# Hybrid decoder layer on eight cores: fused state recurrence, samples' convolution on TensorE, y in 64-column tiles

### What does this kernel compute?

```python
ext = jnp.concatenate([conv0, xbc], axis=1)
conv = conv_b + sum(ext[:, k:k + l] * conv_w[k] for k in range(CONV_W))   # 4 taps
xbc = jax.nn.silu(conv)
...
w_in = cb[..., None] * decay * dt[:, :, None]
y_diag = jnp.einsum('bcqsgr,bcsgrp->bcqgrp', w_in, x)
st = jnp.einsum('bcsgn,bcsgrp->bcgrpn', Bm, xw)
chunk_decay = jnp.exp(a_cs[:, :, -1])
def step(h, inp):
    d, s = inp
    return d[..., None, None] * h + s, h
...
y = y + d_skip * xs
y = y * jax.nn.silu(z)
y = _rmsnorm(y per group of 256 channels)
```

### Which lines change?

Four things. The recurrence's multiplication (128x256) and addition (128x256) become one multiply-add per head (128x64), in chunk order. The samples' convolution leaves VectorE and ScalarE for TensorE: 4 tiles x 4 taps with the diagonal weights that the prompt units use, fed from a bf16 copy; GpSimd copies the three past columns, ScalarE the new ones. For y, x in token-major form has no zero halves any more: the two heads of a pair write partitions 0 to 63 and 64 to 127 in place of adding two zero-padded products. And TensorE's norm sum moves from ahead of projection tile 4 to behind it.

```diff
 def mixer(sb):                     # TensorE
-            if u2:
-                group_norm(u2, k.narrow)
-            if s3:
-                group_norm(s3, k.narrow if i < 18 else (7,))
             if s1:
                 y_state(s1, 0)
             if s2:
                 y_state(s2, 2)
             if un:
-                proj(un, (4, 5))
+                proj(un, (4,))
+            if u2:
+                group_norm(u2, k.narrow)
+            if s3:
+                group_norm(s3, k.narrow if i < 18 else (7,))
+            if un:
+                proj(un, (5,))
...
             if un:
                 conv(un)
+            if s0:
+                conv_s(s0)
...
+    def conv_s(un):
+        u = un.u
+        p = k.take(pe, ('conv', u), k.dense)
+        pe.wait_ge(act_done, ('pre', u, 2))
+        pe.wait_ge(pool_done, ('past', un.g))
+        for j in range(4):
+            seqs = k.pre16_s[:, j, :].rearrange("p (b t) -> p b t", t=11)
+            for tap in range(4):
+                i = mm(p[:, j * 128:(j + 1) * 128], k.DG[:, tap * 4 + j, :], seqs[:, :, tap:tap + 8], tap == 0, tap == 3)
+        i.then_inc(mm_done.up(('conv', u)), 1)
...
 def y_sum(un):
-                    i = mm(p[:, cs], k.x_tm[:, c * 2 + pr, 2 * ee:2 * ee + 2, :], k.W[:, 2 * pr + ee, cs], ee == 0, ee == 1)
+                    i = mm(p[64 * ee:64 * ee + 64, cs], k.x_tm[:, c * 2 + pr, ee, :], k.W[:, 2 * pr + ee, cs])
...
 def silu_x(un):                    # ScalarE, the samples' branch
-            act.wait_ge(dve_done, ('cv', u))
+            act.wait_ge(mm_done, ('conv', u))
...
-            e.activation(k.xcs[un.g % 2][:, :, :], k.cv[:, :, :], AF.Silu).then_inc(act_done.up(('xc', u)), 1)
+            for j in range(4):
+                bcol = VC['conv_b'] + un.idx[j]
+                i = e.activation(k.xcs[un.g % 2][:, j, :], k.of(('conv', u))[:, j * 128:(j + 1) * 128], AF.Silu, bias=k.vec[:, bcol:bcol + 1])
+            i.then_inc(act_done.up(('xc', u), ('out', ('conv', u))), 1)
...
 def states(un):                    # VectorE
-            e.tensor_tensor(dst.rearrange("p (h d) -> p h d", h=4), src.rearrange("p (h d) -> p h d", h=4),
-                            cd[:, 4 * g:4 * g + 4, un.part.c0 + c].unsqueeze(2).to_broadcast([128, 4, 64]), ALU.mult).then_inc(dve_done.up(('Sd', u, c)), 1)
             dve.wait_ge(mm_done, ('dS', u, c // 2 * 2))
-            dve.wait_ge(dve_done, ('Sd', u, c))
-            e.tensor_tensor(dst, dst, k.of(('dS', u, c // 2 * 2))[:, c % 2 * 256:(c % 2 + 1) * 256], ALU.add).then_inc(
-                dve_done.up(('S', u, c), *([('out', ('dS', u, c - 1))] if c % 2 else [])), 1)
+            dS = k.of(('dS', u, c // 2 * 2))
+            for r in range(4):
+                cols = slice(r * 64, (r + 1) * 64)
+                if c:
+                    dve.wait_ge(dve_done, ('Sh', u, c - 1, r))
+                elif un.p or s:
+                    dve.wait_ge(dve_done, ('Sh', (s, g, 0) if un.p else (0, g, 1), 3, r))
+                e.scalar_tensor_tensor(dst[:, cols], src[:, cols], cd[:, 4 * g + r, un.part.c0 + c:un.part.c0 + c + 1],
+                                       dS[:, c % 2 * 256 + r * 64:c % 2 * 256 + (r + 1) * 64], ALU.mult, ALU.add).then_inc(
+                    dve_done.up(('Sh', u, c, r), *([('S', u, c)] + ([('out', ('dS', u, c - 1))] if c % 2 else []) if r == 3 else [])), 1)
...
-    def conv(un):                   # VectorE, the samples' convolution
-        for tap in range(1, 4):
-            for j in range(4):
-                e.scalar_tensor_tensor(cv, pview(j, tap, tap + 8), wcol, cv, ALU.mult, ALU.add)
```

More of the change, by code:

```diff
@@ L247, in __init__ @@
         self.S = sb("S", [128, 8, 256])
-        self.x_tms = sb("x_tms", [128, 2, 4, 64], BF16); self.lbs = sb("lbs", [128, 4, 128])
+        self.x_tms = sb("x_tms", [128, 2, 2, 64], BF16); self.lbs = sb("lbs", [128, 4, 128])
         self.tail16 = sb("tail16", [128, 8, 4, 3], BF16); self.ctail = sb("ctail", [128, 32, 3]); self.ptail = sb("ptail", [128, 8, 15])
         self.xn = sb("xn", [128, 8, NT], BF16)
+        self.pre16_s = sb("pre16_s", [128, 4, 176], BF16)
         wsl = [sb("wsl%d" % i, [128, 8, 512], BF16) for i in range(4)]
@@ L280, in __init__ @@
         self.xc = [carve(BT + i * 4096, [4, 512], BF16) for i in range(2)]
-        self.x_tm = carve(R, [8, 4, 64], BF16); self.B_tm = carve(R + 4096, [4, 128], BF16)
+        self.x_tm = carve(R, [8, 2, 64], BF16); self.B_tm = carve(R + 4096, [4, 128], BF16)
         self.W = carve(R + 5120, [4, 512], BF16); self.yoe = carve(R + 9216, [2, 512])
@@ L296, in __init__ @@
         self.xws = carve(A + 36096, [256], BF16); self.y2s = carve(BT + 12288, [2, 128]); self.B_tms = carve(BT + 13312, [1, 128], BF16)
-        self.cv = self.lbs
         self.rx = carve(B, [512]); self.ax = carve(B + 2048, [512]); self.ex = carve(B + 4096, [512]); self.dt = carve(B + 6144, [512])
@@ L353, in of @@
         return self.bank[self.at_bank[name]]
-def head_halves(t):
-    return t[:, :, 0:4:3, :]
 def pe_program(k, e):
@@ L560, in y_sum_s @@
             for ee in range(2):
-                i = mm(p[:, pr * 128:(pr + 1) * 128], k.x_tms[:, pr, 2 * ee:2 * ee + 2, :], k.Ws[:, 2 * pr + ee, :], ee == 0, ee == 1)
+                i = mm(p[64 * ee:64 * ee + 64, pr * 128:(pr + 1) * 128], k.x_tms[:, pr, ee, :], k.Ws[:, 2 * pr + ee, :])
         i.then_inc(mm_done.up(('yw', u)), 1)
@@ L861, in pre @@
             act.wait_ge(k.cst0_in, ('cst0', un.g))
-            e.copy(k.pre_s[:, j:j + 2, :].rearrange("p j (b t) -> p j b t", t=11)[:, :, :, 3:11],
-                   k.of(('proj', u, j))[:, 0:256].rearrange("p (j b t) -> p j b t", j=2, t=8)).then_inc(act_done.up(('pre', u, j), ('out', ('proj', u, j))), 1)
+            if un.g:
+                act.wait_ge(mm_done, ('conv', (1, un.g - 1, 2)))
+            p = k.of(('proj', u, j))[:, 0:256].rearrange("p (j b t) -> p j b t", j=2, t=8)
+            e.copy(k.pre_s[:, j:j + 2, :].rearrange("p j (b t) -> p j b t", t=11)[:, :, :, 3:11], p)
+            e.copy(k.pre16_s[:, j:j + 2, :].rearrange("p j (b t) -> p j b t", t=11)[:, :, :, 3:11], p).then_inc(act_done.up(('pre', u, j), ('out', ('proj', u, j))), 1)
             return
@@ L889, in to_tokens @@
         act.wait_ge(mm_done, ('x_tm', u))
-        act.wait_ge(pool_done, ('pads', un.sb.s))
-        e.copy(head_halves(k.x_tm[:, :]), k.of(('x_tm', u))[:, :].bitcast(BF16)[:, 0:1024].rearrange("p (c e d) -> p c e d", c=8, e=2)).then_inc(
+        e.copy(k.x_tm[:, :, :, :], k.of(('x_tm', u))[:, :].bitcast(BF16)[:, 0:1024].rearrange("p (c e d) -> p c e d", c=8, e=2)).then_inc(
             act_done.up(('x_tm', u)), 1)
@@ L900, in to_tokens_s @@
         pb = k.of(('turn', u))[:, :].bitcast(BF16)
-        e.copy(head_halves(k.x_tms[:, :]), pb[:, 0:256].rearrange("p (c e d) -> p c e d", c=2, e=2)).then_inc(act_done.up(('x_tm', u)), 1)
+        e.copy(k.x_tms[:, :, :, :], pb[:, 0:256].rearrange("p (c e d) -> p c e d", c=2, e=2)).then_inc(act_done.up(('x_tm', u)), 1)
         if un.g:
@@ L1064, in mixer @@
                 pre(s0, (2, 3))
-                conv_first(s0)
             if i == 0:
@@ L1409, in sample_states @@
                 dve_done.up(('S0', g, q), ('out', ('dS', u, q, b))), 1)
-    def conv(un):
[L1412 to L1416, removed]
-        for tap in range(1, 4):
[L1418 to L1423, removed]
     def views(sb, t, lo, hi):
@@ L1532, in mixer @@
                 sample_states(s2, 2)
-            if s0:
-                conv(s0)
             if i == 17 and sb.first:
@@ L1674, in diag @@
             pool.wait_ge(mm_done, ('conv', b, 3))
+        if sb.s and g:
+            pool.wait_ge(mm_done, ('conv', (1, g - 1, 2)))
         col = VC['conv_w'] + g * 16
@@ L1695, in tails, with past @@
             e.tensor_copy(k.pre16[:, :, 0:3], k.tail16[:, g, :, :]).then_inc(pool_done.up(('pretail', u)), 1)
+    def past(un):
+        pool.wait_ge(k.cst0_in, ('cst0', un.g))
+        if un.g:
+            pool.wait_ge(mm_done, ('conv', (1, un.g - 1, 2)))
+        old, new = [t[:, :, :].rearrange("p j (b t) -> p j b t", t=11) for t in (k.pre_s, k.pre16_s)]
+        for j in range(4):
+            i = e.tensor_copy(new[:, j, :, 0:3], old[:, j, :, 0:3])
+        i.then_inc(pool_done.up(('past', un.g)), 1)
     def pair_sel(sb, g):
@@ L1708, in lbm @@
         if un.sample:
-            pool.wait_ge(act_done, ('xc', u))
+            if g:
+                pool.wait_ge(act_done, ('dec', (1, g - 1, 2)))
             e.tensor_tensor(k.lbs[:, :, :], k.fars[:, :].unsqueeze(1).to_broadcast([128, 4, 128]),
@@ L1768, in mixer @@
             pool.wait_ge(mm_done, ('plg', 0, 7, 1))
-        e.memset(k.x_tm[:, :, :, :], 0.0).then_inc(pool_done.up(('pads', s)), 1)
-        if s:
-            e.memset(k.x_tms[:, :, :, :], 0.0).then_inc(pool_done.up(('pads', s)), 1)
         tails(units[0])
@@ L1783, in mixer @@
                 tails(un)
+            if s0:
+                past(s0)
             if i == 16 and s == 0:
@@ L1915, in s0_load @@
```

(4 more changed lines are left out.)

### What did one profiled run look like?

The page is one execution under the profiler, slowest core; times in us unless marked ns, Lnnn a source line. Parts: engine busy times, 40 slices in busy tenths (PEclk is TensorE's granted clock), DMA queues, the critical chain, the costliest instruction groups (busy, mean ns, idle before and its releaser), DMA issues.

```text
span 2424.6 us, 37500 instructions; the slowest of 8 cores (2414.3 to 2424.6 us)
## 1 busy us (share of the span) xinstructions
PE 2255.8 (93%) x13042; PEld 1117.9 (46%) x13042; DVE 1132.6 (47%) x1900; ACT 965.8 (40%) x1721; POOL 660.4 (27%) x635
## 2 busy tenths in 40 slices
PE   6999999998999999999999988888886999999996
PEld 2444444444444444434555444554543555455553
DVE  2121477777722412145221468888886522422134
ACT  3110477888321311144110366677672311311124
POOL 2001145554210000022001137677663100000003
PEclk9999899999999999999999989999997999999998
DMA  9756423342675644566634616777767664543422
GB/s 157 99 65 75 92 27 45 36 53 36 79 90 119 104 71 68 89 138 157 121 49 65 124 54 134 152 150 145 151 158 141 102 114 75 82 70 53 71 44 79
DMA packets 246694, 226.39 MB, mean 93 GB/s; under 512 B 50832, under 2 KB 213104, under 8 KB 246384
## 3 DMA queue, kind: packets, MB, share of 16 engines
q0 software_dynamic: 207248, 139.78, 43.6%
q1 hardware_dynamic: 39264, 84.22, 11.1%
HBM read 323.58 MB, written 40.15 MB: 150 GB/s over the span
## 4 chain that ended last, share of the span: by engine, by line
PE 79%; DVE 8%; ACT 6%; issue 5%; DMA 1%; POOL 1%; SPq 0%; DVEq 0%; ACTq 0%; POOLq 0%
PE bank L368 78%; ACT sb_arena L960 1%; ACT sb_arena L932 1%; DVE sb_xn L1210 1%; DVE sb_arena L1394 1%; DMA sb_arena<-xT 1%; DVE sb_arena L1210 1%; ACT sb_arena L797 1%; ACT sb_arena L894 1%; POOL sb_arena L1724 1%; DMA sb_arena<-pool 0%; SPq L1907 0%; DVE sb_arena L1286 0%; DVE sb_arena L1398 0%; DVE sb_arena L1372 0%
## 5 line engine op out<-in xcount | busy, mean ns | idle before, releaser
L368 PE MATMUL bank<-sb_xn,sb_wsl 128*128 128x512 bf16 (+1 forms) x5232 | 1041.1, 355 | 42.6 <-DVE sb_arena L1408 23.9
L368 PEld LDWEIGHTS bank<-sb_xn,sb_wsl 128*128 128x128 bf16 x5232 | 477.4, 100 | 554.9 <-issue 91.3
L368 PE MATMUL bank<-sb_arena 128*128 128x512 bf16 (+5 forms) x3432 | 532.8, 303 | 33.5 <-DVE sb_arena L1604 6.9
L368 PE MATMUL bank<-sb_arena,sb_wsl 128*128 128x512 bf16 (+1 forms) x2096 | 406.0, 349 | 1.1 <-DVE sb_arena L1604 0.9
L368 PEld LDWEIGHTS bank<-sb_arena 128*128 128x128 bf16 (+1 forms) x3432 | 273.5, 99 | 262.6 <-issue 59.9
L1220 DVE TENSOR_TENSOR sb_arena<-bank,sb_arena 128x512 bf16<-128x512 f32 (+1 forms) x220 | 134.2, 611 | 479.0 <-PE bank L368 476.5
L818 ACT ACTIVATE sb_arena<-bank 128x512 f32<-128x512 f32 (+1 forms) x220 | 116.8, 533 | 504.9 <-PE bank L368 474.2
L368 PEld LDWEIGHTS bank<-sb_arena,sb_wsl 128*128 128x128 bf16 x2096 | 190.6, 99 | 200.6 <-issue 3.6
L368 PE MATMUL bank<-sb_xn,sb_arena 128*128 128x512 bf16 (+1 forms) x1168 | 224.6, 348 | 1.9 <-DVE sb_xn L1210 1.8
L797 ACT ACTIVATE sb_arena<-sb_arena 128x512 bf16<-128x512 f32 (+1 forms) x200 | 100.3, 556 | 286.2 <-DVE sb_arena L1232 219.5
L1232 DVE SCALAR_TENSOR_TENSOR sb_arena<-bank,sb_arena 128x512 f32<-128x512 f32 (+1 forms) x80 | 48.9, 611 | 245.1 <-PE bank L368 245.1
(11 more groups left out here) (154 smaller groups left out, 1982.3 us busy)
## 6 DMA issues: line engine op xcount, KB each, us to landing
sb_wsl<-w_gu POOLq DMA_DIRECT2D x25, 1024.0 KB, 16.7
sb_wsl<-w_in POOLq DMA_DIRECT2D x48, 512.0 KB, 12.8
sb_arena<-ssm SPq DMA_DIRECT2D x32, 512.0 KB, 7.0
o_ssm_s<-sb_arena SPq DMA_DIRECT2D x32, 512.0 KB, 5.5
sb_arena<-w_gu POOLq DMA_DIRECT2D x13, 1024.0 KB, 14.6
sb_wsl<-w_d POOLq DMA_DIRECT2D x9, 1024.0 KB, 12.5
sb_wsl<-w_in POOLq DMA_DIRECT2D x32, 256.0 KB, 12.6
hscr<-sb_arena SPq DMA_DIRECT2D x4, 2048.0 KB, 10.5
```

What stands on the lines that cost most here:

```text
L368: return e.matmul(out, l, r, start=start, stop=stop)
```

### How long did it take before?

| what | value |
|---|---|
| time, median of 3 runs | 2428.2 us (2426.79 to 2430.48) |
| the profiled execution | 2426.18 us, span of the slowest core 2424.6 us |
| PE busy | 2255.8 us (93%) |
| DVE busy | 1132.6 us (47%) |
| ACT busy | 965.8 us (40%) |
| POOL busy | 660.4 us (27%) |
| first mixer, 290 to 725 us: PE, DVE, ACT, POOL busy | 410.22, 299.49, 286.21, 190.28 us |
| second mixer, 1420 to 1860 us: PE, DVE, ACT, POOL busy | 368.26, 352.60, 290.41, 291.96 us |
| one stage with a projection of samples, 1641 to 1668 us | 22.39, 23.87, 19.18, 17.40 us |
| the stage after it, 1668 to 1694 us | 22.56, 21.10, 19.60, 21.56 us |

### What was predicted before the run?

The prediction took TensorE in the second mixer to wait for VectorE's long queue. Its terms, -28 + 7 - 5 - 1 = -27 us, gave 2401 us, range 2384 to 2419.

### Faster or slower?

The kernel now needs 0.69% less time.

The changed kernel took 2413.3 us (median) against 2428.2 us; the ratio is 0.9931 (95% interval 0.9918 to 0.9945), which is 17 us less.

The account below looks back on a forecast made before the run.

Parts of the forecast that it names:

- 28 us of regained waits: Second mixer: of TensorE's 38.0 us of waits on two VectorE releases (25.4 and 12.6 us), 28 us are regained.
- 7 us of new matmuls: TensorE: 8 x 16 more matmuls of 128 columns, at most 9.9 us, next to full tiles rather 7.
- 5 us from overlapping tiles: y matmuls, both mixers: two 64-column tiles save up to 20 us if they overlap, otherwise nothing; 5 taken.
- 1 us in the first mixer: First mixer, where TensorE is busy 410 of 435 us: about 1 us of gain expected.
- what bounds the second mixer: Second mixer: TensorE waits for VectorE, whose long queue is busy 45 us in one pair of stages (27 + 26 us).
- the size of the recurrence: VectorE's recurrence: sixteen operations on 64 columns at 0.2 us, 3.2 us in all, 1.4 us less per unit.
- the next limit: Second mixer: GpSimd and ScalarE, busy 39 us in the same stage pair, will hold the next waits.
- the later norm sum as a gain: Second mixer: the norm's sum one tile (1.9 us) later covers most of the 12.6 us wait at L1372.
- the strongest way to a slower kernel: Later norm sum frees banks of projections 4 and 5 later; convolution waits 1 us in 32 stages: 2453 us; slower 0.07.
- the convolution's share: Second mixer: the samples' convolution leaves VectorE's queue, 3.23 us in a stage pair.

### Why was the prediction right in direction and too high in size?

The forecast was 2401 us (2384 to 2419), from 28 us of regained waits, 7 us of new matmuls, 5 us from overlapping tiles and 1 us in the first mixer. Measured were 2413.3 us against 2428.2, ratio 0.9931 (0.9918 to 0.9945).

**The main cause of the gain is the fused recurrence.** Alone in the kernel before it gave a ratio of 0.9917 (0.9901 to 0.9932), 20 us; with it alone taken out of the changed kernel the ratio was 0.9992 (0.9961 to 1.0024). It runs right ahead of the operation with which VectorE releases a bank that TensorE wants for its next projection. It shrank from 4.61 to 3.15 us per unit, and TensorE's waits on that release went from 25.4 to 14.8 us with the fused recurrence alone and to 3.3 us in the changed kernel. That it is the place and not the load was shown by leaving the recurrence slow and moving it behind the release: the wait fell from 23.0 to 1.0 us and the ratio to 0.9935.

**Right: what bounds the second mixer, and the size of the recurrence.** It was said that TensorE waits there for VectorE, and that sixteen operations on 64 columns would take 3.2 us per unit; they took 3.15. What was not seen is that this step alone would give the whole gain.

**Right: where the gain would be.** The first mixer was to give 1 us and gave 1.4; six stage pairs of the second gave 13.7.

**Wrong: "I take 28 of the 38 us as regained".** TensorE had waited 38 us for two releases of VectorE: the samples' state additions (25.4 us) and the last product of W, the weights of y (12.6 us). These two waits did fall, by 33 us together. But the sum of all of TensorE's waits in the stretch went only from 77.3 to 63.5 us, 13.8 us, half of what was counted. The waits that grew are on releases of ScalarE: its copies of projections 2 and 3 (1.2 us of waits before, 12.6 after), the copies of the last tokens ahead of them (0.6, 5.1) and the silu of z (none, 6.8). The prediction named ScalarE and GpSimd as the next limit, by their busy time, and priced it with a share of the waits; what had to be read was the time at which ScalarE reaches those copies, behind the exponentials of the decay and the squares of y. Moving the copies ahead of the squares took that wait to 4.0 us and a stage pair from 51.3 to 49.3 us, and the whole to 2405.8 us, ratio 0.9911 (0.9894 to 0.9927). It was not the shorter list of VectorE that called these waits up: with the fused recurrence alone, and with everything but the later norm sum, the wait on the copies stayed at 1.2 us. The later norm sum did, as the next step tells. Without it the waits fell by 19.6 us, still short of 28: 10.7 of the 12.6 us on the last product of W were back.

**Wrong: the later norm sum as a gain.** The change has TensorE form the norm's sum one projection tile later. It was to cover most of the 12.6 us on the last product of W. It did (1.6 us left), and cost more elsewhere: the matmuls that moved up to its place wait for ScalarE's copies, and the logarithm and exponential of the norm end later, with the silu of z behind them, whose bank TensorE wants. With the sum alone put back to its earlier place the kernel took 2406.4 us, ratio 0.9914 (0.9899 to 0.9929); all waits of the stretch were 57.7 us, not 63.5. Its interval and that of the changed kernel just overlap, and the trace has the same sign: 50.6 us per stage pair against 51.3. This is the mechanism that the prediction gave as the strongest way to a slower kernel, at a fraction of its price.

**Wrong: the convolution's share.** It was the larger part of the time taken from VectorE, 3.2 us of a stage pair. On TensorE it costs 9.3 us of busy time; 7 were counted, less than the 9.9 us that its row gave (0.077 us each), with no row for the difference. Put back alone on VectorE and ScalarE, the waits on two VectorE operations rise from 9.2 to 23.6 us, some on ScalarE fall, and the ratio is 0.9942 (0.9928 to 0.9955). It pays for itself; the 3 us beyond that are not clear of noise. In VectorE's list it had stood behind the state additions of its stage, where the recurrence stood ahead; that this is why its 3.2 us weighed so little is likely and was not tried by itself.

**Too high: the 64-column tiles.** 5 us were counted for an overlap. No run had the tiles alone. But in the first mixer there are no samples to convolve, and there the kernel with the fused recurrence alone needs 19.66 us for a stage and the one with the tiles besides (and with the norm's sum in its old place) 19.56, with the same wait of 0.9 us in each stage: 0.10 us for sixteen matmuls, an estimated 3 us over 30 stages. At full overlap half of the sixteen, at 0.077 us each (37.0 us for 481), would have gone, 0.6 us. Four such matmuls of the samples, from the first start to that of the next operation, took 0.27 us before (1675.44 to 1675.71) and 0.30 us after (1667.55 to 1667.85). The Trainium skill, page "TensorEngine Tiling (Array Packing)", section "Theoretical Speedup", gives up to 2x for a dimension of 64 or less; this pair of tiles, each with weights of its own and only 128 columns to stream, came nowhere near that.

**Not in the sum: the clock.** Over six stage pairs of the second mixer TensorE of the slowest core was busy 281.2 us before and 278.5 us after, though it had the convolution's matmuls to do as well. Its granted clock was 0.91 of full speed in the first of these pairs before and 0.97 after, 0.96 and 0.98 in the five that follow (on most cores 0.97 and 1.00, then 0.97 and 0.98). That covered what the convolution cost, and it is luck as far as the forecast goes: no term stood for it. A part of the main cause came this way too. With the recurrence alone fused, where TensorE does the same matmuls as before, one core gained 13.1 us over the six pairs, 8.8 us of it idle time and 4.4 us busy time, at a clock of 0.98 in place of 0.97. The clock alone is not the cause: with the recurrence alone put back it was 0.98 in the five pairs as well, and each took 53.1 us in place of 51.3. What raised it stays open.

### What carries over to other kernels?

Count what stands in an engine's list ahead of the release that another engine waits for. Here 1.46 us per unit taken out ahead of it was worth 20 us of the kernel, and leaving the slow operations as they were but moving them behind it gave back 14 us. Work that moves to the bound engine has to be paid there: 3.2 us per sample unit taken off VectorE cost 9.3 us on TensorE and came out even. Before a wait is counted as regained, look up when the next bank in the ring is released and by whom; here 33 us of waits went and 23 us came up on three releases of ScalarE. When a set of changes comes out ahead, take each out once, and try the strongest alone: here one of four gave all of it, and another most likely took some back.

### What did the runs show of the hardware?

Sixteen multiply-adds on 64 columns (3.15 us) were shorter than eight operations on 256 columns (4.61 us). On VectorE an operation took 0.20 us at 64 columns (eight in 1.61 us) and 0.27 us at 128 (twelve in 3.23 us) where none waits for the one right before it: about 1 ns per column and 0.13 us fixed, an estimate from these two rows. The eight large ones added up to 3.8 us busy and stood 0.1 us apart; each has to wait for the one before. The Trainium skill, page "VectorE: DVE Perf Modes", section "The TRN2 errata — SBUF-src ops pay a fixed extra latency per instruction", advises tiles of 512 elements or more so that the fixed cost spreads; the fixed part is there in our rows too, but half the columns and no waits between neighbours outweighed twice the number of instructions.

The granted clock of five stage pairs of the second mixer, on the slowest core, was not the same from kernel to kernel: 0.96 before (TensorE busy 231.66 of 263.66 us), 0.98 after (232.02 of 256.35) and 1.00 with the copies moved ahead (a stage pair of 49.3 us). It did not simply follow the busy share: with the norm's sum put back it was 0.97 in this row, at the highest share of all.

```profile
1486.24:1739.46 253.22, 233.50 (x1807) 127.28 (x1804) 205.03 (x420) 187.13 (x361) 186.79 (x186) 0.97 0.73 151
```

What sets it there stays open.
